# Four buffers of transposed probabilities with a later value product, and overflow tiles that reload their up weights by halves in one loop

## The chip, the cores and the metric

The kernel runs on one core of a Trainium2 chip. The time is that of one execution on the device, in microseconds; of several runs the median is given.

## What is computed

Two layers over 256 context and 512 latent tokens of width 1024, all in float32. In each layer a combined input projection feeds four head groups: a chunked gating MLP, a short convolution, grouped-query attention (GQA, 4 heads of 64) and multi-head latent attention (MLA, 4 heads of 96). Their outputs are normalised, projected and added; then comes a mixture of 16 experts, two for each token. Layer 0 computes all six tiles of 128 tokens, layer 1 only the four latent ones. The parts that matter here:

```python
def _attention(q, k, v, scale):
    s = jnp.einsum('bqhgd,bkhd->bhgqk', q, k).astype(jnp.float32) * scale
    p = jax.nn.softmax(s, axis=-1).astype(v.dtype)
    return jnp.einsum('bhgqk,bkhd->bqhgd', p, v)

# _hier_moe
gate, up = jnp.split(jnp.einsum('bld,edf->blef', h, w_up), 2, axis=-1)
return jnp.einsum('blef,efd->bld', jax.nn.silu(gate) * up * combine[..., None], w_down)
```

## The kernel before

Each engine has its own instruction stream, written out by hand, and the streams meet at semaphores. SP issues nearly all DMAs in the order of its stream.

**Attention.** For every tile of queries there are eight heads, in pairs; k counts the heads of a layer (48 in layer 0, 32 in layer 1). For head k TensorE makes the scores (`scores`, two banks of PSUM in turn), VectorE their maximum (`row_max`, L1433), ScalarE the exponential (`exp`, L1064) into one of two buffers PB, TensorE the transposes (L1683) into banks 4 and 5, VectorE (L1469) and ScalarE (L859) copy one half each into PT, one buffer for the even and one for the odd head of a pair. The value product of a pair (`values`) comes in TensorE's stream at the next even k, just before the transposes of head k; `out_evac` and `out_tp` turn the pair's result, `pair_out` divides it by the sums. So an iteration of TensorE is: scores(k+1); at even k the values of the pair before, at odd k its output transpose; transposes(k); in layer 0, at odd k, a share of layer 1's modulation (`mod1_columns`, `mod1_rows`). ScalarE's is: exp(k+1), at even k the copy of the value product's result, the copy of head k's transposes, in layer 0 at odd k the copies of the modulation. A few other jobs stand at fixed k (`LATE`, `SQUARES_AT`, `NORM_AT`).

**Experts.** 16 experts take 128 rows each, in three slots of weights and rows (`expert`). For each: eight transposes of the rows G, copies, eight accumulating products with the up weights (16 matmuls in the trace), silu and product, two transposes, the down product, copies to yo, and a store. What does not fit in 128 rows goes to overflow tiles, in slot 1, one after another, counted by a register v. Their steps are counted by the semaphore `step`, nine for a tile: transposes 1, copies 3, up product 4, silu 5, product 6, transposes 7, copy 8, down product 9. SP loads the first overflow tile as soon as expert 13's down product is done (L660 to L666), then stores experts 12 to 14 (`store_y`, L642), waits for slot 1's stores, and in layer 0 loads the small weights of layer 1 (`load_small`, L533 to L539), in layer 1 two tiles of the residual (L524). Then it stores expert 15 and waits for the stores of all slots. In a loop (L683 to L694) it reloads rows and up weights of the next tile after the up product, the down weights after the down product, and stores the tile. At the end it releases POOL with `end` (L700), which gathers the expert rows of each token (L758) for the combination.

Of the kernel before, what the change touches and what calls it, by code (L numbers as in the profile page):

```python
# [21 lines left out]
P = 128  # L22
# [85 lines left out]
def block_kernel(nc, consts, x, c, ctx, c_ctx, w_mod, b_mod, g_attn_norm, w_in, sgu_v_gain, sgu_w,  # L108
# [72 lines left out]
    LATE = {6: ("gqa", -2), 8: ("mla", -2), 10: ("gqa", -1), 12: ("mla", -1), 14: ("conv", 0)}  # L181
# [7 lines left out]
    with es:  # L189
# [68 lines left out]
        PT = [SC[2], SC[3]]  # L258
# [143 lines left out]
        STEP = dict(tp=1, ev=3, up=4, sg=5, a=6, aT=7, aTs=8, dn=9)  # L402
        STEPS = 9
        ov = {}
        for l in LAYERS:
            ov[l] = {s: sem(f"ov{l}_{s}") for s in ("up", "down", "g", "step", "yd", "ya", "st", "end")}
# [77 lines left out]
        def _(sp):  # L484
            def load_unit(u):
                kind, l, i = u
                n = UI[u]
                if before(n) is not None:
                    if l and units[before(n)][1] == 0 and n >= L0_UNITS:

                        sp.wait_ge(e_dn, NE)
                        sp.wait_ge(ov[0]["end"], 1)
# [72 lines left out]
            for l in LAYERS:  # L565
# [69 lines left out]
                for t in full(l)[:2]:  # L635
                    load_x("c", l, t)

# [19 lines left out]

                sp.wait_ge(r_pos, l + 1)
                v = nc.sync.value_load(ctl[0:1, 12:13], min_val=0, max_val=NOV)
                o = ov[l]  # L660
                sp.wait_ge(e_dn, NE * l + NE - 2)
                with sp.If(v > 0):
                    e = nc.sync.value_load(ctl[0:1, 0:1], min_val=0, max_val=NE - 1)
                    sp.dma_start(G[1], hsv[NE]).then_inc(o["g"], 16)
                    sp.dma_start(eup(1), w_up[l, e].rearrange("(k p) n -> p k n", p=P)).then_inc(o["up"], 16)
                    sp.dma_start(edn(1), w_down[l, e].rearrange("(k p) n -> p k n", p=P)).then_inc(o["down"], 16)  # L666
                for s in range(3):
                    store_y((NE - 1) // 3 - 1, s)
                sp.wait_ge(y_st[1], 16 * in_slot[1] * (l + 1))
                sp.sem_inc(o["st"], 16)  # L670
                if l == 0:

                    sp.wait_ge(lg_ok, fn(0, T - 1) + 1)
                    load_small(1)
                else:
                    for t in full(l)[2:]:
                        x_arrived(sp, "c", l, t - 2)
                        load_x("c", l, t)
                store_y((NE - 1) // 3, 0)
                for s in range(3):  # L680
                    sp.wait_ge(y_st[s], 16 * in_slot[s] * (l + 1))
                with sp.If(v > 0):
                    with sp.Fori(1, v) as i:  # L683
# [30 lines left out]
        def _(pool):  # L714
# [46 lines left out]
            for l in LAYERS:  # L761
# [85 lines left out]
                for s in range(3):  # L847
                    pool.wait_ge(y_st[s], 16 * in_slot[s] * (l + 1))
# [1420 lines left out]
```

## Time and profile before

| | |
|---|---|
| runs shown | 1572.52 us median of 3 (1571.57 to 1576.06) |
| profiled execution | 1563.72 us, span 1561.9 us, mean granted clock of TensorE 0.928 |
| TensorE busy | 1317.0 us (84%) |
| VectorE, ScalarE, POOL busy | 484.3, 378.1, 210.1 us |
| attention, layer 0 | about 302 to 450 us |
| experts, then 3 overflow tiles, layer 0 | 607 to 798, 798 to 856 us |
| attention, layer 1 | about 1096 to 1197 us |
| experts, then 2 overflow tiles, layer 1 | 1306 to 1498, 1498 to 1532 us |
| loads of up weights, 2048 KB each | 37, median 12.5 us from issue to landing |

A row of the timeline gives the start and the duration in us, the engine (PE is TensorE, PEld its weight load, DVE VectorE, ACT ScalarE, SPq the queue of DMAs that SP issues), the line, output and input, and how many instructions were merged; behind it in brackets the idle time before and what ended it. Most matmuls have line L1680 and most transposes L1683, since helpers record them: go by the names of the tiles.

### The profile page before, as it was taken

What the parts mean: (1) busy time and instruction counts of PE and PEld (TensorE: products, weight loads), DVE (VectorE), ACT (ScalarE), POOL (GpSimd) and SP (SyncE); (2) the same over time, 40 slices, a digit from 0 to 9 for tenths busy, and PEclk for the clock granted to TensorE, in tenths of its full rate; (3) what the DMA queues carried; (4) which work ended last, traced back from release to release, by engine and by line L of the source; (5) the groups of instructions that cost most, each with busy time, mean ns of one, the idle gap of its engine ahead of it and who ended that gap; (6) DMA issues with size and microseconds to landing.
All of it is one profiled execution on the core that took longest, in us unless ns stands there. A gap on an engine that the chain in (4) does not pass through costs nothing.

```text
span 1561.9 us, 16314 instructions
## 1 busy us (share of the span) xinstructions
PE 1317.0 (84%) x5828; PEld 729.1 (47%) x5828; DVE 484.3 (31%) x1096; ACT 378.1 (24%) x983; POOL 210.1 (13%) x389
## 2 busy tenths in 40 slices
PE   4898999999999954999976268899899965999971
PEld 2454545556665542444432134345665542444430
DVE  0341133445534450111110345134554550111114
ACT  2320121355533110111110222012554200111111
POOL 0250024400001002000000226034100101000001
PEclk8999999999999976999998579999999966999996
DMA  9997411654341127899874673001500126999874
GB/s 323 352 394 265 162 55 54 247 212 163 109 163 68 54 95 263 315 367 366 301 249 161 202 231 122 0 0 41 203 1 2 68 94 241 323 362 360 296 260 175
DMA packets 142314, 301.30 MB, mean 193 GB/s; under 512 B 10842, under 2 KB 33316, under 8 KB 142244
## 3 DMA queue, kind: packets, MB, share of 16 engines
q1 hardware_dynamic: 136144, 279.30, 50.3%
q0 software_dynamic: 5760, 20.97, 3.7%
q8 instruction: 43, 0.70, 0.2%
q14 instruction: 27, 0.22, 0.1%
q10 hardware_dynamic: 340, 0.10, 0.0%
HBM read 240.06 MB, written 60.29 MB: 192 GB/s over the span
## 4 chain that ended last, share of the span: by engine, by line
PE 75%; DMA 7%; DVE 5%; issue 3%; ACT 3%; POOL 2%; SPq 1%; ACTq 0%; DVEq 0%; POOLq 0%
PE ps L1680 66%; PE ps L1683 9%; DMA weights<-y_sorted,positions 2%; DMA weights<-in_w_expert_up 2%; DMA y_sorted<-h_transposed 1%; POOL h_sorted L842 1%; DVE scratch L1235 1%; DMA weights<-in_w_expert_down 1%; DMA h_sorted<-h_transposed,positions 1%; ACT h_transposed L961 1%; POOL weights L758 1%; DVE weights L1269 0%; DVE weights L1235 0%; POOL small L735 0%; DMA keys_values<-h_sorted 0%
## 5 line engine op out<-in xcount | busy, mean ns | idle before, releaser
L1680 PE MATMUL ps<-weights,keys_values 128*128 128x512 f32 x752 | 341.8, 608 | 21.3 <-DMA weights<-in_w_expert_up 14.0
L1680 PEld LDWEIGHTS ps<-weights,keys_values 128*128 128x128 f32 x752 | 144.9, 195 | 201.5 <-issue 195.1
L1680 PE MATMUL ps<-weights,h_transposed 128*128 128x512 f32 (+1 forms) x512 | 218.8, 582 | 17.4 <-ACT h_transposed L961 11.6
L1680 PEld LDWEIGHTS ps<-weights,h_transposed 128*128 128x128 f32 x512 | 99.2, 199 | 122.0 <-issue 118.9
L1680 PE MATMUL ps<-weights,scratch 128*128 128x512 f32 x296 | 133.9, 595 | 5.8 <-ACT scratch L859 5.8
L1235 DVE TENSOR_TENSOR scratch<-scratch,ps 128x256 f32<-128x256 f32 (+1 forms) x43 | 19.0, 446 | 338.2 <-ACT scratch L1175 221.1
L1683 PE MATMUL ps<-constants,scratch 128*128 128x128 f32 (+2 forms) x552 | 87.4, 280 | 42.9 <-ACT sgu_w_transposed L859 15.8
L1680 PE MATMUL ps<-h_transposed,weights 128*128 128x512 f32 (+1 forms) x288 | 109.2, 538 | 9.6 <-DVE y_conv L1235 7.9
L1683 PEld LDWEIGHTS ps<-constants,scratch 128*128 128x128 f32 (+2 forms) x552 | 63.0, 140 | 81.1 <-issue 32.7
L758 POOL DMA_INDIRECT weights<-y_sorted,positions x20 | 21.3, 1067 | 503.5 <-SPq L700 498.5
L1680 PE MATMUL ps<-keys_values,h_transposed 96*128 96x384 f32 (+3 forms) x288 | 86.9, 502 | 1.4 <-ACT broadcast_rows L859 1.4
L859 ACT ACTIVATE keys_values<-ps 128x512 f32<-128x512 f32 (+3 forms) x89 | 44.0, 494 | 181.2 <-PE ps L1683 139.9
L735 POOL TENSOR_TENSOR small<-small,constants 128x4 f32<-128x4 f32 (+3 forms) x86 | 85.7, 997 | 7.2
L1064 ACT ACTIVATE scratch<-ps,small 128x768 f32<-128x768 f32 (+1 forms) x80 | 65.2, 816 | 83.5 <-DVE small L1433 83.3
L1680 PEld LDWEIGHTS ps<-h_transposed,weights 128*128 128x128 f32 x288 | 55.6, 195 | 62.6 <-issue 60.4
L1433 DVE TENSOR_REDUCE small<-ps 128x1 f32<-128x768 f32 (+1 forms) x80 | 67.9, 850 | 51.1 <-PE ps L1680 50.4
L731 POOL TENSOR_SCALAR small<-small 128x4 f32<-128x4 f32 (+1 forms) x54 | 10.8, 200 | 533.4 <-ACT y_attention L1081 245.9
L1683 PE MATMUL ps<-constants,keys_values 128*128 128x128 f32 x296 | 40.3, 281 | 49.7 <-DMA keys_values<-h_sorted 47.4
L1680 PEld LDWEIGHTS ps<-weights,scratch 128*128 128x128 f32 x296 | 53.3, 190 | 60.9 <-issue 57.4
L859 ACT ACTIVATE scratch<-ps 128x384 f32<-128x384 f32 (+3 forms) x123 | 52.5, 428 | 86.0 <-PE ps L1680 62.9
L1680 PE MATMUL ps<-weights,y_norm_transposed 128*128 128x512 f32 x160 | 70.4, 593 | 0.0
L1175 ACT ACTIVATE scratch<-ps 128x256 f32<-128x256 f32 x32 | 12.3, 385 | 208.3 <-PE ps L1680 208.3
(182 smaller groups left out, 1386.8 us busy)
## 6 DMA issues: line engine op xcount, KB each, us to landing
weights<-in_w_expert_up SPq DMA_DIRECT2D x37, 2048.0 KB, 12.5
weights<-in_w_mod SPq DMA_DIRECT2D x24, 2048.0 KB, 8.4
weights<-in_w_expert_down SPq DMA_DIRECT2D x37, 1024.0 KB, 8.6
keys_values<-h_sorted SPq DMA_DIRECT2D x37, 512.0 KB, 7.3
y_sorted<-h_transposed SPq DMA_DIRECT2D x37, 512.0 KB, 7.7
h_sorted<-scratch SPq DMA_DIRECT2D x7, 2048.0 KB, 18.3
weights<-in_w_out SPq DMA_DIRECT2D x4, 2048.0 KB, 7.9
weights<-in_w_in SPq DMA_DIRECT2D x6, 1024.0 KB, 12.1
```

Of the source, the lines that this page charges most:

```text
L731: link(pool.tensor_scalar(ss, ss, inv, EPS, MUL, ADD))
L735: return pool.tensor_tensor(out, ss, half.to_broadcast([P, n]), ALU.pow)
L758: pool.indirect_dma_start(out=yg[b][a], out_offset=None, in_=ys, in_offset=bass.IndirectOffsetOnAxis(ap=posi[:, t, a:a + 1], axis=0)).then ...
L842: pool.indirect_dma_start(out=hs, out_offset=bass.IndirectOffsetOnAxis(ap=posi[:, t, a:a + 1], axis=0), in_=hTf[:, t, :], in_offset=None). ...
L859: return act.activation(out, in_, ACT.Copy)
L961: last = act.activation(hT[:, i, k, :], ps[0][:, k * P:(k + 1) * P], ACT.Identity, bias=modc[:, l, k, s:s + 1], scale=a1[:, l, k, s:s + 1])
L1064: act.activation(chunks(PB[w % 2], t), score(w, t), ACT.Exp, bias=nmax[:, u:u + 1], accum_out=esum[:, u:u + 1]).then_inc(s_p, 1)
L1175: act.activation(sg[s], UB[s][:, 0:FE], ACT.Silu).then_inc(e_sg, 1)
L1235: return dve.tensor_tensor(out, a, b, op)
L1433: dve.tensor_reduce(nmax[:, u:u + 1], score(w, t), AX.X if t < TC else AX.XY, ALU.max, negate=True).then_inc(s_mx, 1)
L1680: return pe.matmul(out, lhsT, rhs, start=start, stop=stop)
L1683: return pe.transpose(out, in_, ident[0:n, 0:n])
```

## The change

Attention: PT has four pairs of half buffers, the new ones in weights and tables that are idle then. A pair's value product comes at odd k, one head later, its output transpose and `pair_out` at the next even k; the copies of head k wait for the value product of two pairs ago. `LATE` moves by one, and in layer 0 the modulation moves to even k.

Overflow tiles: all of a tile's loads stand in one loop over the v tiles; the stores of experts 12 to 14 and, in layer 1, the residual's loads stand ahead of it. The rows are reloaded after the transposes, the up weights in two halves, each after its half of the up product, with a semaphore for each half; a tile has ten steps. ScalarE issues the store of expert 15 and those of the overflow tiles. POOL itself waits for them, with one multiplication ahead of the gathers, and `end` is gone. `load_small` of layer 1 moves ahead of the expert loop.

```diff
-    LATE = {6: ("gqa", -2), 8: ("mla", -2), 10: ("gqa", -1), 12: ("mla", -1), 14: ("conv", 0)}
+    LATE = {7: ("gqa", -2), 9: ("mla", -2), 11: ("gqa", -1), 13: ("mla", -1), 15: ("conv", 0)}
...
-        PT = [SC[2], SC[3]]
+        wqbf = wqb[:, :, :].rearrange("p k n -> p (k n)")
+        PT = [(v[:, 0:384], v[:, 384:768]) for v in (SC[2], SC[3], wqbf)]
+        PT += [(wsT[:, :, :].rearrange("p h n -> p (h n)")[:, 0:384], wkvb[:, 0:384])]
...
-        STEP = dict(tp=1, ev=3, up=4, sg=5, a=6, aT=7, aTs=8, dn=9)
-        STEPS = 9
+        PARTS = 2
+        STEPS = 10
+        STEP = {s: STEPS + n for s, n in dict(tp=1, ev=3, up0=4, up=5, sg=6, a=7, aT=8, aTs=9, dn=10).items()}
+        FREE = {s: STEP[s] - STEPS for s in ("tp", "up0", "up", "dn")}
...
# SP, ahead of the expert loop
+                if l == 0:
+                    sp.wait_ge(lg_ok, fn(0, T - 1) + 1)
+                    load_small(1)
...
# SP, behind the loads of expert 15
+                for s in range(3):
+                    store_y((NE - 1) // 3 - 1, s)
+                if l:
+                    for t in full(l)[2:]:
+                        x_arrived(sp, "c", l, t - 2)
+                        load_x("c", l, t)
                 sp.wait_ge(r_pos, l + 1)
                 v = nc.sync.value_load(ctl[0:1, 12:13], min_val=0, max_val=NOV)
                 o = ov[l]
+                sp.sem_inc(o["step"], STEPS)
                 sp.wait_ge(e_dn, NE * l + NE - 2)
                 with sp.If(v > 0):
...
+                    with sp.Fori(0, v) as i:
                         e = nc.sync.value_load(ctl[0:1, bass.ds(i, 1)], min_val=0, max_val=NE - 1)
...
+                        wu = w_up[l, e].rearrange("(k p) n -> p k n", p=P)
+                        sp.wait_ge(o["step"], i * STEPS + FREE["tp"])
                         sp.dma_start(G[1], hsv[i + NE]).then_inc(o["g"], 16)
...
+                        n = KT // PARTS
+                        sp.wait_ge(o["step"], i * STEPS + FREE["up0"])
+                        sp.dma_start(eup(1)[:, 0:n, :], wu[:, 0:n, :]).then_inc(o["up0"], 16)
+                        sp.wait_ge(o["step"], i * STEPS + FREE["up"])
+                        sp.dma_start(eup(1)[:, n:, :], wu[:, n:, :]).then_inc(o["up1"], 16)
+                        sp.wait_ge(o["step"], i * STEPS + FREE["dn"])
                         sp.dma_start(edn(1), w_down[l, e].rearrange("(k p) n -> p k n", p=P)).then_inc(o["down"], 16)
...
# POOL
+                o = ov[l]
+                pool.wait_ge(y_st[1], 16 * in_slot[1] * (l + 1))
+                pool.sem_inc(o["st"], 16)
+                v = nc.gpsimd.value_load(ctl[0:1, 12:13], min_val=0, max_val=NOV)
+                pool.wait_ge(o["st"], v * 16 + 16)
+                link(pool.tensor_tensor(mrs[:, 0:1], half, half, MUL))
...
# ScalarE, attention
-                    if k % 2 == 0 and k >= 2:
+                    if k % 2 and k >= 3:
                         out_evac(w // 2 - 1)
                     act.wait_ge(p_tp, w + 1)
-                    act.wait_ge(o_ps, w // 2)
-                    copy(PT[w % 2][:, nk // 2:nk], bank(5)[:, 0:nk // 2]).then_inc(p_eva, 1)
+                    if w >= 4:
+                        act.wait_ge(o_ps, w // 2 - 1)
+                    copy(PT[w % 4][1][:, 0:nk // 2], bank(5)[:, 0:nk // 2]).then_inc(p_eva, 1)
...
# ScalarE, behind the experts, and in the overflow loop
+                act.wait_ge(e_yd, NE * (l + 1) + 1)
+                act.wait_ge(e_ya, NE * (l + 1) + 1)
+                act.dma_start(ysv[NE - 1], yo[0]).then_inc(y_st[0], 16)
...
+                        act.wait_ge(o["ya"], i + 2)
+                        act.wait_ge(o["yd"], i + 2)
+                        act.dma_start(ysv[i + NE], yo[1]).then_inc(o["st"], 16)
...
# TensorE, attention
-                    if k % 2 == 0 and k >= 2:
+                    if k % 2 and k >= 3:
...
                         values(w // 2 - 1)
-                    if k % 2 and k >= 3:
+                    if k % 2 == 0 and k >= 4:
...
-                        out_tp(w // 2 - 1)
+                        out_tp(w // 2 - 2)
...
-                    if l == 0 and k % 2:
+                    if l == 0 and k % 2 == 0:
...
# TensorE, overflow tile
-                        pe.wait_ge(o["up"], i * 16 + 16)
-                        for k in range(KT):
-                            last = mm(bank(2), GT[1][:, k, :], eup(1)[:, k, :], k == 0, k == KT - 1)
-                        last.then_inc(o["step"], 1)
+                        for c in range(PARTS):
+                            pe.wait_ge(o[f"up{c}"], i * 16 + 16)
+                            for k in range(c * KT // PARTS, (c + 1) * KT // PARTS):
+                                last = mm(bank(2), GT[1][:, k, :], eup(1)[:, k, :], k == 0, k == KT - 1)
+                            last.then_inc(o["step"], 1)
```

## Rows read from the trace of the kernel before

**Rows 1.** The profile's page: the span and its instructions.

```profile
span 1561.9 us, 16314 instructions
```

**Rows 2.** Waits of TensorE, layer 1's attention, 1108 to 1185: us, times, longest.

```profile
PE ps L1680 <- issue: 6.6, 13, 0.8
```

**Rows 3.** Timeline, layer 1's attention: start, us, engine, line, out<-in, count, idle before.

```profile
1174.44 0.92 PE L1680 MATMUL ps<-keys_values,h_transposed 64*128 64x384 f32 x4
...
1175.46 0.82 PE L1683 MATMUL ps<-constants,scratch 128*128 128x128 f32 x6
...
1176.20 0.92 PE L1680 MATMUL ps<-keys_values,h_transposed 64*128 64x384 f32 x4
...
1176.40 0.90 ACT L1064 ACTIVATE scratch<-ps,small 128x768 f32<-128x768 f32 x1 [1.36 <-DVE small L1433]
...
1177.29 0.48 ACT L859 ACTIVATE scratch<-ps 128x384 f32<-128x384 f32 x1
...
1177.87 1.53 PE L1680 MATMUL ps<-scratch,keys_values 128*64 128x128 f32 x24 [0.75 <-issue]
...
1184.00 1.53 PE L1680 MATMUL ps<-scratch,keys_values 128*64 128x128 f32 x24 [0.44 <-issue]
```

**Rows 4.** Waits of TensorE, latent part of layer 0's attention, 350 to 446.

```profile
PE ps L1683 <- DVE scratch L1469: 0.4, 1, 0.4
```

**Rows 5.** Windows: us, busy (x) per engine, then PEclk, DMA share, GB/s.

```profile
798.00:860.00 62.00, 41.33 (x102) 18.25 (x102) 5.41 (x9) 5.89 (x12) 0.00 (x0) 0.88 0.51 172
...
802.00:804.00 2.00, 2.00 (x3) 0.72 (x3) 0.00 (x0) 0.00 (x0) 0.00 (x0) 0.50 0.66 200
```

**Rows 6.** Timeline, overflow tiles of both layers: products on TensorE and one copy.

```profile
800.25 8.83 PE L1680 MATMUL ps<-weights,keys_values 128*128 128x512 f32 x16 [0.78 <-DVE keys_values L1665]
...
811.10 3.67 PE L1680 MATMUL ps<-weights,scratch 128*128 128x512 f32 x8 [0.66 <-ACT scratch L859]
...
815.68 0.69 DVE L1665 COPY keys_values<-ps 128x512 f32<-128x512 f32 x1
...
821.68 8.54 PE L1680 MATMUL ps<-weights,keys_values 128*128 128x512 f32 x16 [6.04 <-DMA weights<-in_w_expert_up]
...
841.11 8.80 PE L1680 MATMUL ps<-weights,keys_values 128*128 128x512 f32 x16 [4.31 <-DMA weights<-in_w_expert_up]
...
1499.76 7.13 PE L1680 MATMUL ps<-weights,keys_values 128*128 128x512 f32 x16 [0.78 <-DVE keys_values L1665]
...
1517.10 8.80 PE L1680 MATMUL ps<-weights,keys_values 128*128 128x512 f32 x16 [3.64 <-DMA weights<-in_w_expert_up]
```

**Rows 7.** Timeline, SP's queue at the overflow tiles (issue times of DMAs).

```profile
780.61 0.34 SPq L664 DMA_DIRECT2D keys_values<-h_sorted  x1
...
782.26 11.41 SPq L642 DMA_DIRECT2D y_sorted<-h_transposed  x3
...
810.83 0.36 SPq L687 DMA_DIRECT2D keys_values<-h_sorted  x1
...
1481.40 11.80 SPq L642 DMA_DIRECT2D y_sorted<-h_transposed  x3
```

**Rows 8.** Lines L664 and L665, first overflow tile: its rows, its up weights.

```profile
DMA to landing us min/median/max: 3.5/3.5/3.5
...
DMA to landing us min/median/max: 9.9/9.9/9.9
```

**Rows 9.** Chain of waits: two stores of expert or tile outputs.

```profile
782.77 13.29 DMA y_sorted<-h_transposed
...
856.62 2.65 DMA y_sorted<-h_transposed
```

**Rows 10.** Timeline, SP's queue at expert 0 of layer 0.

```profile
604.82 1.05 SPq L524 DMA_DIRECT2D x_tile<-x_mid  x2
...
618.67 0.36 SPq L648 DMA_DIRECT2D keys_values<-h_sorted  x1
```

**Rows 11.** Timeline, POOL: an operation on 128x1.

```profile
873.31 0.57 POOL L735 TENSOR_TENSOR small<-small,constants 128x1 f32<-128x1 f32 x1
```

More of the change, by code:

```diff
@@ L398, in block_kernel @@
         y_st = [sem(f"expert_stored{s}") for s in range(3)]
-        STEP = dict(tp=1, ev=3, up=4, sg=5, a=6, aT=7, aTs=8, dn=9)
-        STEPS = 9
+        PARTS = 2
+        STEPS = 10
+        STEP = {s: STEPS + n for s, n in dict(tp=1, ev=3, up0=4, up=5, sg=6, a=7, aT=8, aTs=9, dn=10).items()}
+        FREE = {s: STEP[s] - STEPS for s in ("tp", "up0", "up", "dn")}
         ov = {}
         for l in LAYERS:
-            ov[l] = {s: sem(f"ov{l}_{s}") for s in ("up", "down", "g", "step", "yd", "ya", "st", "end")}
+            ov[l] = {s: sem(f"ov{l}_{s}") for s in ("up0", "up1", "down", "g", "step", "yd", "ya", "st")}
         c_in = [sem(f"comb_in{b}") for b in range(T - TC)]
@@ L667, in _ @@
[L667 to L683, printed above, removed]
+                    with sp.Fori(0, v) as i:
                         e = nc.sync.value_load(ctl[0:1, bass.ds(i, 1)], min_val=0, max_val=NE - 1)
-                        j = i - 1
-                        sp.wait_ge(o["step"], j * STEPS + STEP["up"])
+                        wu = w_up[l, e].rearrange("(k p) n -> p k n", p=P)
+                        sp.wait_ge(o["step"], i * STEPS + FREE["tp"])
@@ L844, in _ @@
                 pool.wait_ge(sc_done, 16 * 2 * (lastf + 1))
+                o = ov[l]
[4 more added lines that the diff above has]
+                link(pool.tensor_tensor(mrs[:, 0:1], half, half, MUL))
                 for s in range(3):
                     pool.wait_ge(y_st[s], 16 * in_slot[s] * (l + 1))
-                pool.wait_ge(ov[l]["end"], 1)
                 for t in full(l)[:2] if l == 0 else full(l):
@@ L1994, in values @@
                     for k in range(nk // P):
+                        hf, c = divmod(k, nk // P // 2)
                         for a in range(2):
+                            probs = PT[(2 * p + a) % 4][hf]
                             vv = vC[:, k, (u + a) // 2 * HD:((u + a) // 2 + 1) * HD] if u < HEADS \
                                 else vD[:, k, (u + a - HEADS) * HD:(u + a - HEADS + 1) * HD]
-                            last = mm(bank(6)[a * HD:(a + 1) * HD, 0:P], vv, PT[a][:, k * P:(k + 1) * P], k == 0, k == nk // P - 1)
+                            last = mm(bank(6)[a * HD:(a + 1) * HD, 0:P], vv, probs[:, c * P:(c + 1) * P], k == 0, k == nk // P - 1)
                     last.then_inc(o_ps, 1)
@@ L2030, in _ @@
                         scores(k + 1)
-                    if k % 2 == 0 and k >= 2:
+                    if k % 2 and k >= 3:
                         if l == 0:
-                            pe.wait_ge(mod_sb, 12 + k // 2)
-                            pe.wait_ge(mod_cols, 12 + k // 2 - 1)
+                            pe.wait_ge(mod_sb, 12 + k // 2 + 1)
+                            pe.wait_ge(mod_cols, 12 + k // 2)
                         values(w // 2 - 1)
-                    if k % 2 and k >= 3:
+                    if k % 2 == 0 and k >= 4:
                         if late == "gqa":
@@ L2065, in _ @@
                     last.then_inc(p_tp, 1)
-                    if l == 0 and k % 2:
+                    if l == 0 and k % 2 == 0:
                         if k // 2:
@@ L2069, in _ @@
                         mod1_rows(k // 2)
+                out_tp((w0 + nw) // 2 - 2)
                 merge_tp(tl[0])
```

24 lines of the change are left out of this document (5 added, 19 removed).

## The prediction

> **What bounds the kernel now.** I read the page first for the profiled execution: a span of 1561.9 us [rows 1], 1563.72 us in all, 8.80 us below the median of 1572.52 of the runs shown. The sum below is made against the profiled execution and carried over to the median. TensorE is nearly always busy, so a gain has to come out of its own idle time. Two stretches of it are touched.
>
> First the attention of layer 1. The waits of TensorE there [rows 2] show 6.6 us in 13 waits, all just ahead of a value product. The timeline [rows 3] shows why. ScalarE's copy of the odd head's probabilities runs from 1177.29 to 1177.77, since the exponential of the next head (1176.40) stands ahead of it in ScalarE's order; the value product starts at 1177.87 and was idle 0.75 before. In a pair of MLA heads the idle time is 0.44 (row 1184.00). In the latent part of layer 0's attention the same view shows one wait of 0.4 in 96 us [rows 4]: there the layer-1 modulation products stand between the transposes and the value product and cover the copy.
>
> Second the overflow tiles, three in layer 0 and two in layer 1 (37 loads of up weights, 16 of each layer are experts). In 798 to 860 TensorE is busy 41.33 of 62 us [rows 5]. The products of a later tile's up weights wait 6.04, 4.31 and 3.64 us for the reload [rows 6], and each is at 1.2 GHz at its start: it takes 8.54 to 8.83 us where the one at 1499.76 takes 7.13; the granted clock at 802 to 804 is 0.50 [rows 5].
>
> **Attention, layer 1.** The value product of a pair moves behind the next scores, one head later, and reads probabilities copied two heads ago, so its wait goes. 15 of 16 pairs had one (the last product comes after the loop); 15 x 6.6/13 = 7.6 us. What is late next? The transposes of head k need the copy of head k-1, which in ScalarE's order follows exp(k). From scores(k) at 1174.44 to the end of that copy at 1177.77 it is 3.33 us. On TensorE there will be, from scores(k) to transposes(k) of an even head: the scores themselves (0.85), the value product of 1.53, the odd head's transposes (0.74, 1175.46 to 1176.20), the next scores and the output transpose (1.02, 1174.44 to 1175.46). That is 4.1 us, 0.8 more than needed, so no new stall in steady state. At the start, with no value product until the fourth head, the transposes of the third wait about 1 us for its exponential (estimate: 3.33 less the 0.85 + 0.74 + 0.85 that are left between them). Sum -6.6; bounds -8.5 (all idle time, none at the start) and -2.
>
> **Attention, layer 0.** Same products in the same cycle, shifted by a head together with the modulation products, so no latent stall to remove [rows 4]. The start costs half a microsecond, and at the end the value product of the pair before the last now follows a modulation product whose row copy it waits for. +0.8; bounds -1 and +2.
>
> **Overflow, later tiles.** Before, from the end of one up product to the end of the next: 809.08 to 830.22 = 21.14, to 849.91 = 19.69, and in layer 1 1506.89 to 1525.90 = 19.01; 59.8 in all [rows 6]. In the first also 1.75 us between product end and the row reload at 810.83 [rows 7] as SP first waited for the store of expert 15, which it had issued late, behind the small weights; both are off SP's way afterwards. Afterwards the first half is reloaded when its half product is done, the second at the end. Half of 2 MB takes 3 to 3.5 us after the start-up: of the first tile's transfers the rows landed 3.5 and the up weights 9.9 us after issue, issued 0.54 later [rows 8], so 2 MB took 7.0. A half thus lands about 5.5 after its issue. From a product's end it is 5.7 to the end of the down product (809.08 to 814.77) and 1.7 for transposes and copy (to 816.38), and ScalarE's part below adds 0.3: 7.7 to the next product. The first half is issued 3.6 before that end and has 11.3; the second has 7.7 and the 3.6 of the other half product, 11.3 as well. So no wait for weights is left, and TensorE's own chain is the period: 7.13 + 5.7 + 2.0 = 14.8. The 2.0 is 1.7 and 0.3, because ScalarE now issues the tile's store (0.34 to 0.36 each on SP [rows 7]) ahead of its copy of the next tile's rows. Three times 14.8 is 44.5: -15.3. If the clock drops in each, 1.7 more: -10.2. At 800.25 it dropped after an idle time of only 0.78, at 1499.76 after the same 0.78 it did not [rows 6], so I take half, -12.8. Bounds -15.5 and -8. "TensorE: Matmul & The Clock Gate" in the Trainium skill (What's actually happening) says that activity releases the throttle; by that alone the shorter gaps would keep 2.4 GHz and this term would be -15.3. The row at 800.25 speaks for some drops in spite of it.
>
> **Overflow, first tile.** This is the price. Before, SP issued its loads at 780.61, when expert 13 was done [rows 7]. Now they stand behind the stores of experts 12 to 14, the last issued by 793.67 (1493.20 in layer 1, and there two loads of the residual, 0.4 each, come too). For two register loads, branch and loop I take 1.5 us, an estimate under the 1.75 from 809.08 to 810.83, which held a branch, a loop and one load besides the store's landing. So the rows are issued at 795.2, 14.6 later. They land at 798.7, in time; the first half at 802.3, the second at 805.8, both at 3.5 us a half. The half products then run 802.4 to 806 and 806 to 809.6 at full clock, to 811.3 with a drop, against 809.08: +0.5 or +2.2, and with some share for expert 15's store I take +1.8. In layer 1 the residual's 1 MB (3.5 less what ran before) and 0.8 us go ahead: halves at 1503.7 and 1507.2, end 1510.8 or 1512.5 against 1506.89: +4.7. Sum +6.5; bounds +1 and +10. That the transfers land in the order of issue is what the sum needs; for it: store 13, issued right behind 3.5 MB, took 13.29 us where one alone takes 2.65 [rows 9]. Expert 15's store comes from ScalarE at about 798.2, while the halves are under way, and no row of before shows two such queues at work. The page "DMA: Bandwidth & Descriptors" of the Trainium skill (Issuing engines are not separate DMA queues) has the DMAs of both run on the same 16 engines and interleave. By that rule the 512 KB go between the halves, the second comes 1.3 us later in each layer, and the sum would be about 2 us less of a gain, an estimate: 1563.4.
>
> **Small things.** Layer 1's small weights, 12 issues of about 0.45, move to 605.9, where SP is next needed at 618.67 [rows 10]: 12.8 us cover 5.4. Uncovered, they would delay expert 3's reload, and that is not used before experts 1 and 2 are done: 0, bound +1. POOL takes over the last wait, a hop less (-0.1), and gets a multiplication ahead of the gathers, on the path in both layers: 0.2 to 0.6 for 128x1, nearest row 0.57 [rows 11]; with its chain +0.5 each, +1.0. The extra semaphore step per tile lies inside TensorE's product: 0.
>
> **Sum.** -6.6 + 0.8 - 12.8 + 6.5 + 1.0 = -11.1: 1563.7 to 1552.6 profiled, 1572.5 to 1561.4 by the median.
>
> **Rivals.** (a) The attention gains nothing: the wait moves to the transposes of even heads. For it: copy and exponential keep their order. Against: 4.1 against 3.3 us. It would give -4.5, 1568.0. Chance 0.10.
> (b) The halves do not do what they say: they share the rings and land together, as late as the whole did, 9.9 us after issue. In later tiles 11.3 us still cover that. In the first tile both halves come at 795.7 + 9.9 = 805.6 and the product ends near 813.5 (+4.5); in layer 1, with 1 MB more ahead, 1508.5 and 1516.5 (+9.6). That is 14.1 instead of 6.5: -3.5, 1569.0. For it: all are issued within 2 us. Against: rows and up weights landed 7.0 apart. Chance 0.11.
> (c) Slower: the new wait stands in layer 0's attention. ScalarE's copies of the modulation rows come, after the shift, right before the exponential of the odd head and the copy that an even head's transposes need. Against: before, the same copies were as near, mirrored. If each of 24 pairs waited 0.8 us there, and layer 1 gained nothing as in (a), it is +19.2 on -5.3: +13.9, 1586.4. It decides from 0.4 us for a pair on, where the sum passes the +4.7 that count. Chance 0.06.
>
> **How the numbers follow.** The forecast has 0.73, its own range by the bounds (not all at one end at once) 1552 to 1568. 0.3%, 4.7 us, is what a measurement of this kernel can tell from no change. (a) and (b) lie within it, but (a) at its edge, and I give 0.06 of them to faster: faster 0.79, same 0.15, slower 0.06. The range holds (a) and (b), with 2 us above (b) for its bounds, and leaves (c) out: 1551 to 1571.
>
> **What would show it.** Attention right: in layer 1 the value products start without idle time, GQA pairs come 0.75 us closer, MLA pairs 0.44, and the wait row of [rows 2] is gone; wrong if the transposes have it instead. Overflow right: the later up products lie about 15 to 16.5 us apart, with no wait for a half; the first tile's rows are issued near 795.2 and its up product shows a wait before or within it. Wrong, if the first tile's end comes over 10 us later than now, or a second half is waited for in later tiles. The clock term: 0.50 or 1.00 at the start of each up product.

## The result, and the profile after

The changed kernel takes 1560.89 us, the median of five runs (1556.59 to 1563.71), against 1572.52 for the kernel before; the ratio is 0.9922 [0.9899, 0.9945]. A second comparison on another chip gave 1560.73 against 1572.40, ratio 0.9946 [0.9917, 0.9975] (a ratio with its interval is not the quotient of the medians). So the change is worth 8 to 12 us, near the forecast of 11.1. But the forecast reached this number with one term far off, outside its own bounds, and others that made up for a part of it.

The profiled execution of the changed kernel was the slowest of its five, that of the kernel before was 8.8 us under its median; both have the same span [rows 1]:

```profile
span 1561.9 us, 16348 instructions
```

So the totals of the two profiles say nothing, and the stages have to be measured one by one, each from one landmark on TensorE to the next.

| stage, us | before | after | difference | forecast |
|---|---|---|---|---|
| layer 1's attention, first scores to first output product | 100.43 | 92.14 | -8.3 | -6.6 |
| layer 0, first scores to expert 0's transposes | 305.01 | 306.12 | +1.1 | +0.8 |
| first overflow tile, end of expert 15's down product to end of the up product, layer 0 / 1 | 11.84 / 10.11 | 19.18 / 19.11 | +16.3 | +6.5 |
| three later overflow tiles, up product to up product | 59.84 | 45.76 | -14.1 | -12.8 |
| last down product to first gather, both layers | 4.56 + 4.53 | 4.61 + 4.58 | +0.1 | +1.0 |
| sum | | | -4.9 | -11.1 |

The rest of the two spans differs by +4.9 in stages that the change does not touch (+1.9 of it ahead of layer 0's attention). The first tile was also slower in this execution than in the second one of the changed kernel, the yardstick below, which has +13.1 there; with that in its place the sum is -8.1. The remaining 3 us up to the medians' 11.6 are not accounted for by stages.

**Attention of layer 1.** The waits of TensorE in 1100 to 1190 (us, times, longest):

```profile
PE ps L1687 <- ACT scratch L1057: 1.4, 1, 1.4
PE ps L1687 <- ACT scratch L852: 0.9, 1, 0.9
...
PE ps L1687 <- ACT mla_w_qb_s L852: 0.3, 1, 0.3
```

The row of 6.6 us in 13 waits [rows 2] is gone. What is left is at the two ends: the 1.4 was there before, the 0.9 is the new wait of the third head's transposes, which the forecast had at about 1 us, the 0.3 is at the last head. The timeline of TensorE shows the value product without an idle time in brackets, now behind the next scores, where [rows 3] had 0.75:

```profile
1106.28 0.85 PE L1687 MATMUL ps<-constants,scratch 128*128 128x128 f32 x6 [0.91 <-ACT scratch L852]
1106.96 1.46 PE L1684 MATMUL ps<-keys_values,h_transposed 96*128 96x384 f32 x4
1108.35 1.53 PE L1684 MATMUL ps<-scratch,keys_values 128*64 128x128 f32 x24
1109.81 0.88 PE L1687 MATMUL ps<-constants,scratch 128*128 128x128 f32 x6
```

From value product to value product a GQA pair now takes 4.87 us instead of 5.69, an MLA pair 5.61 instead of 6.13. That is 0.82 and 0.52, each 0.07 or so more than the idle time that the wait view had shown.

**Overflow tiles.** The timeline of TensorE, products of layer 0's three tiles:

```profile
798.04 3.70 PE L1684 MATMUL ps<-weights,scratch 128*128 128x512 f32 x8 [0.74 <-ACT scratch L852]
803.63 1.09 PE L1687 MATMUL ps<-constants,keys_values 128*128 128x128 f32 x8 [1.89 <-DMA keys_values<-h_sorted]
810.95 9.97 PE L1684 MATMUL ps<-weights,keys_values 128*128 128x512 f32 x16 [6.22 <-DMA weights<-in_w_expert_up]
...
829.08 7.13 PE L1684 MATMUL ps<-weights,keys_values 128*128 128x512 f32 x16 [1.59 <-ACT keys_values L852]
...
844.31 7.13 PE L1684 MATMUL ps<-weights,keys_values 128*128 128x512 f32 x16 [1.53 <-ACT keys_values L852]
```

The later tiles do what was forecast: no wait for weights, 15.29, 15.23 and (layer 1) 15.24 us from product to product, all at 7.13, that is at 2.4 GHz. The first tile does not. Its up product ends at 820.92, 19.18 us behind the down product above it, where it was 11.84. SP's queue in the same stretch, and two answers of the view of DMA issues for single issues (KB, us to landing), the first half at 801.04 and the down weights and ScalarE's store at 802.3 and 802.5:

```profile
800.42 0.36 SPq L681 DMA_DIRECT2D keys_values<-h_sorted  x1
801.04 0.41 SPq L684 DMA_DIRECT2D weights<-in_w_expert_up  x1
801.69 0.38 SPq L686 DMA_DIRECT2D weights<-in_w_expert_up  x1
802.32 0.37 SPq L688 DMA_DIRECT2D weights<-in_w_expert_down  x1
```

```profile
weights<-in_w_expert_up SPq DMA_DIRECT2D x1, 1024.0 KB, 9.8
...
weights<-in_w_expert_down SPq DMA_DIRECT2D x1, 1024.0 KB, 13.8
y_sorted<-h_transposed ACTq DMA_DIRECT2D x1, 512.0 KB, 9.3
```

The second half took 11.9. The two halves, the down weights and ScalarE's store land between 810.8 and 816.1, the two halves 2.8 us apart. A half that is reloaded in a later tile, with little beside it, lands 5.3 to 5.5 us after its issue here. The rows came late too: in layer 0 their transposes waited 1.89 us for them, in layer 1 4.30, but the first half came later still. The clock adds its part; windows of TensorE's busy time, PEclk, DMA share and GB/s:

```profile
806.00:808.00 2.00, 0.00 (x0) 0.00 (x0) 0.00 (x0) 0.00 (x0) 0.00 (x0) 0.62 0.95 325
808.00:810.00 2.00, 0.00 (x0) 0.00 (x0) 0.00 (x0) 0.00 (x0) 0.00 (x0) 0.50 1.03 412
810.00:812.00 2.00, 1.05 (x2) 0.57 (x3) 0.00 (x0) 0.00 (x0) 0.00 (x0) 0.50 1.06 416
812.00:814.00 2.00, 2.00 (x4) 0.94 (x3) 0.00 (x0) 0.00 (x0) 0.00 (x0) 0.50 1.03 421
814.00:816.00 2.00, 2.00 (x3) 0.68 (x2) 0.00 (x0) 0.00 (x0) 0.00 (x0) 0.50 0.52 211
816.00:818.00 2.00, 2.00 (x5) 0.91 (x4) 0.00 (x0) 0.00 (x0) 0.00 (x0) 0.82 0.08 31
```

TensorE stands still, the granted clock goes to 0.50 (1.2 GHz), and the product that follows takes 9.97 us instead of 7.13. The clock alone explains that: from 810.95 to about 816.7 the product runs at half speed, which costs 2.9 us. It never waits for its second half, which had landed at 813.6, while the last eight of its sixteen matmuls run from 817.3 on. The waits of TensorE in 806 to 821 (us, times, longest) have only the one ahead of the product:

```profile
PE ps L1684 <- DMA weights<-in_w_expert_up: 6.2, 1, 6.2
```

### The profile page after: what moved, and what is told of

The parts are those of the page before. It is cut to its first block, busy times and chain, and to the rows that moved or that the text cites. A ratio compares the mean times of both kernels' runs of the same rounds, so it can differ in the third digit from the quotient of the medians.

```text
span 1561.9 us, 16348 instructions
## 1 busy us (share of the span) xinstructions
PE 1320.2 (85%) x5828; PEld 731.1 (47%) x5828; DVE 484.3 (31%) x1096; ACT 376.1 (24%) x983; POOL 209.8 (13%) x391
## 4 chain that ended last, share of the span: by engine, by line
PE 72%; issue 11%; DVE 5%; DMA 4%; ACT 3%; POOL 2%; POOLq 0%; ACTq 0%; DVEq 0%
PE ps L1684 63%; PE ps L1687 9%; DMA weights<-y_sorted,positions 2%; POOL h_sorted L830 1%; DVE scratch L1237 1%; DMA h_sorted<-h_transposed,positions 1%; ACT h_transposed L954 1%; POOL weights L746 1%; DVE weights L1271 0%; DVE weights L1237 0%; POOL small L723 0%; DMA keys_values<-h_sorted 0%; DMA y_sorted<-h_transposed 0%; ACT y_attention L932 0%; DVE small L1435 0%
## 5 line engine op out<-in xcount | busy, mean ns | idle before, releaser
L719 POOL TENSOR_SCALAR small<-small 128x4 f32<-128x4 f32 (+1 forms) x54 | 10.7, 198 | 525.8 <-ACT y_attention L1074 238.9
L1687 PEld LDWEIGHTS ps<-constants,keys_values 128*128 128x128 f32 x296 | 35.4, 147 | 58.7 <-issue 50.9
```

What stands on the lines that cost most here:

```text
L719: link(pool.tensor_scalar(ss, ss, inv, EPS, MUL, ADD))
L1687: return pe.transpose(out, in_, ident[0:n, 0:n])
```

## The experiments

**The two parts alone.** Attention only: the kernel before with the hunks on PT, `LATE`, the copies, value products and modulation. Overflow only: with all the others.

> Only the attention's part: four buffers of transposed probabilities and the later value product; the overflow tiles stay as before. Theory T (stage lengths of the two profiles: layer 1's attention -8.3, layer 0's +1.1): about -7.2 us against the kernel before, 1565.3 by the median, ratio 0.9954. Rival R (the overflow part carries the gain of the medians, -11.6, as the prediction's sum had it with -5.3 for the attention): -5 us or less, ratio 0.997 or above. In the profile both want layer 1's attention near 92 us from its first scores to its first output product.

Measured: ratio 0.9960 [0.9933, 0.9987] (1563.93 against 1570.36 us), -6.4 us. Layer 1's attention took 92.15 us. The profile shows the mechanism and the size of the attention's term; the ratio alone could not, as its interval holds 0.997 of rival R too. (The forecast had -5.8 for the attention in both layers; the -5.3 in the text above is what it had for the overflow part.)

> Only the overflow tiles' part (loop over all tiles, half-wise reloads, stores by ScalarE, layer 1's small weights earlier); the attention stays as before. Theory T (stage lengths of the two profiles: first tile +7.3 and +9.0, three later tiles -14.1 together, the stage from the end of expert 15 to the first gather +2.4 in all): between 0 and +3 us against the kernel before, ratio 1.000 to 1.002. Rival R (what the medians say, -11.6, less what the attention gives): -4 to -6 us, ratio 0.996 to 0.9975. Then one of the two profiles that were compared showed a stage longer or shorter than it usually is.

Measured: ratio 0.9987 [0.9964, 1.0009], -2.1 us with an interval that holds 0. The two parts add to -8.5. The stage from expert 15 to the first gather came to -1.4 in both layers together: later tiles again 15.2 us apart, the first tile 16.06 and 18.38. So the overflow part, which the forecast had at -5.3 with POOL, gives little: the first tile eats what the later ones gain.

**Buffers without the new order.**

```diff
-        PT = [SC[2], SC[3]]
+        PT = [(v[:, 0:384], v[:, 384:768]) for v in (SC[2], SC[3], wqbf)]
+        PT += [(wsT[:, :, :].rearrange("p h n -> p (h n)")[:, 0:384], wkvb[:, 0:384])]
...
-                    act.wait_ge(o_ps, w // 2)
+                    if w >= 4:
+                        act.wait_ge(o_ps, w // 2 - 1)
```

> The kernel before with the four buffers of transposed probabilities alone: the value product stays where it was, one head after its pair; the overflow tiles as before. Theory T (the idle 6.6 us came from the order: the product waits for the odd head's copy of the same head, which stands behind the next exponential on ScalarE, whatever buffer it goes to): no gain, within 1 us of the kernel before in layer 1's attention (about 100 us from first scores to first output product), the wait row of 6.6 us still there. Rival R (it came from buffers: the copy waits until a buffer is free): the 8 us of the attention-only kernel are there with the buffers alone.

Measured: ratio 1.0012 [0.9990, 1.0035]; layer 1's attention 100.40 us, and in 1094 to 1200 TensorE waits (us, times, longest):

```profile
PE ps L1684 <- issue: 7.9, 15, 0.9
```

Buffers alone give nothing; the order gives the gain. By the order of the streams they are needed so that the product can come a head later; the new order without them was not run.

**The first tile's loads ahead of the stores.** In the changed kernel, SP issues the first tile's rows, halves and down weights as soon as expert 13's down product is done, and the loop starts with the second tile:

```diff
+                with sp.If(v > 0):
+                    e = nc.sync.value_load(ctl[0:1, 0:1], min_val=0, max_val=NE - 1)
+                    wu = w_up[l, e].rearrange("(k p) n -> p k n", p=P)
+                    n = KT // PARTS
+                    sp.dma_start(G[1], hsv[NE]).then_inc(o["g"], 16)
+                    sp.dma_start(eup(1)[:, 0:n, :], wu[:, 0:n, :]).then_inc(o["up0"], 16)
+                    sp.dma_start(eup(1)[:, n:, :], wu[:, n:, :]).then_inc(o["up1"], 16)
+                    sp.dma_start(edn(1), w_down[l, e].rearrange("(k p) n -> p k n", p=P)).then_inc(o["down"], 16)
                 for s in range(3):
                     store_y((NE - 1) // 3 - 1, s)
...
-                    with sp.Fori(0, v) as i:
+                    with sp.Fori(1, v) as i:
```

> The changed kernel, but the loads of the first overflow tile are issued where the kernel before had them, when expert 13 is done and ahead of the stores of experts 12 to 14; the loop of reloads begins with the second tile. Theory T (first tile late because its loads start after the stores, +7.3 and +9.0): both first tiles back to 10 to 12 us from the end of expert 15 to the end of the up product, -14 to -16 us against the changed kernel, about 1546 to 1548 us, ratio 0.983 to 0.985 to the kernel before. Rival R (the loads ahead of the stores push these back, and through the slot's last wait the store of tile 1's slot, or the clock stays low through the first tile anyway): only -4 to -8 us, ratio near 0.988.

Measured: 1546.00 us, ratio 0.9829 [0.9797, 0.9861]. First tiles 11.89 and 10.11 us, as before the change. The timeline of TensorE, layer 0:

```profile
806.21 1.09 PE L1695 MATMUL ps<-constants,keys_values 128*128 128x128 f32 x8 [1.11 <-DVE h_transposed L1658]
808.16 8.83 PE L1692 MATMUL ps<-weights,keys_values 128*128 128x512 f32 x16 [0.86 <-ACT keys_values L860]
```

By the first tiles that is 13.0 and 16.3 us less than in the two profiles of the changed kernel, the whole price of the place, and it answers rival R: the stores behind the loads cost nothing that shows, though the clock fell here too (8.83). It did so after a gap of 0.86 us, and not in layer 1 after one of 0.79 (7.13).

**The same, behind two of the three stores.**

```diff
                 load_expert(NE - 1, 0)
+                for s in range(2):
+                    store_y((NE - 1) // 3 - 1, s)
...
-                for s in range(3):
-                    store_y((NE - 1) // 3 - 1, s)
+                store_y((NE - 1) // 3 - 1, 2)
```

> The kernel with the early first tile, but its loads are issued behind the stores of experts 12 and 13 and ahead of that of expert 14. Theory T (what the changed kernel pays is SP's wait for expert 14's output, the only one of the three that is not ready yet): nearly all of the gain of the early first tile is kept, the first tile's up product within 1 us of it (11 to 13 us from the end of expert 15 to its end), ratio 0.982 to 0.985. Rival R (512 KB each of two stores ahead of the halves cost as well): first tile 2 to 4 us later in each layer, ratio 0.986 to 0.989.

Measured: 1547.36 us, ratio 0.9855 [0.9800, 0.9910]; first tiles 10.23 and 10.11 us. The rows go out at 788.77, and the store of expert 14 at 799.33. The ratio lies between the two theories, and the first tiles decide for T. So in layer 0, of the stretch that the change puts ahead of the loads, the part that costs is one wait, that for expert 14's output, about 10 us. In layer 1 this run moves the residual's loads behind the first tile's as well, so there the two are not told apart.

**A whole reload.** In the changed kernel, the up weights come in one transfer when the up product is done, and both halves of the product wait for it:

```diff
-                        sp.wait_ge(o["step"], i * STEPS + FREE["up0"])
-                        sp.dma_start(eup(1)[:, 0:n, :], wu[:, 0:n, :]).then_inc(o["up0"], 16)
                         sp.wait_ge(o["step"], i * STEPS + FREE["up"])
-                        sp.dma_start(eup(1)[:, n:, :], wu[:, n:, :]).then_inc(o["up1"], 16)
+                        sp.dma_start(eup(1), wu).then_inc(o["up0"], 16)
```

> The changed kernel, but the up weights of an overflow tile are reloaded in one transfer of 2 MB when its product is done; the product still counts in two halves. Theory T (the halves are what frees the later tiles): the whole lands 7 to 10 us after issue, against 7.7 to 8.1 us until the next product needs it, so each of the three later tiles waits 0 to 2 us and may lose the clock for 1.7: +2 to +10 us against the changed kernel, ratio to the kernel before 0.994 to 0.998. Rival R (what shortened the later tiles is that the store's wait is no longer ahead of the row reload and SP's whole queue; halves are worth nothing): later periods within 0.5 us of 15.2, ratio as the changed kernel's, 0.992. First tile: T has it as late as now or up to 2 us later, its product then without an inner wait.

Measured: ratio 1.0011 [0.9991, 1.0031], above T's range; against the two ratios of the changed kernel the halves are worth 10 to 14 us. The later products, timeline of layer 0:

```profile
831.69 8.80 PE L1682 MATMUL ps<-weights,keys_values 128*128 128x512 f32 x16 [2.52 <-DMA weights<-in_w_expert_up]
...
849.54 7.10 PE L1682 MATMUL ps<-weights,keys_values 128*128 128x512 f32 x16 [2.48 <-DMA weights<-in_w_expert_up]
```

Up product to up product it is 17.88, 16.15 and 16.28 us, 50.3 in all. Of the 14.1 us that the later tiles gained, 59.8 - 50.3 = 9.5 come from the rest (rows reloaded early, no stores on SP's way), 50.3 - 45.8 = 4.5 from the halves. The other gain of the halves is in the first tile, 42.4 us here in both layers against 38.3 in the first profile of the changed kernel and 35.0 in the second: its 2 MB land 12.6 us after issue in layer 0 and 11.2 in layer 1, and with halves the product starts on the first of them. Together that is 8.6 to 11.9 us, the size of what the ratios say.

**What makes the halves late.** First SP holds the down weights back until the second half has landed, and with them, as it issues in order, all that follows, the rows of the next tile too; then those rows are also made to wait for the next half product, which for the first tile adds nothing; and the changed kernel runs again as a yardstick.

```diff
                         sp.wait_ge(o["step"], i * STEPS + FREE["dn"])
+                        sp.wait_ge(o["up1"], i * 16 + 16)
                         sp.dma_start(edn(1), w_down[l, e].rearrange("(k p) n -> p k n", p=P)).then_inc(o["down"], 16)
```

```diff
-                        sp.wait_ge(o["step"], i * STEPS + FREE["tp"])
+                        sp.wait_ge(o["step"], i * STEPS + FREE["up0"])
                         sp.dma_start(G[1], hsv[i + NE]).then_inc(o["g"], 16)
...
-                        sp.wait_ge(o["step"], i * STEPS + FREE["up0"])
```

> The changed kernel, but SP issues a tile's down weights (1 MB) only when the second half of its up weights has landed. Theory T (the first tile's halves land 9.8 and 11.9 us after issue, where a lone half takes 5.3, since all transfers under way share the DMA engines, the later ones too): both halves of the first tile land 1.5 to 3 us earlier after their issue, the up product ends that much sooner in each layer, down weights late but covered or with a wait of 1 to 2 us: -1 to -5 us against the changed kernel. Rival R (transfers are served in the order of issue, and the halves are late because of what was issued ahead of them, the stores and the rows): landings as in the changed kernel within 0.5 us, time the same or up to 3 us more through the down weights.

> The changed kernel, but neither a tile's down weights (until the second half has landed) nor the rows of the next tile (until the first half product is done) are issued while its halves are under way. Theory T (all transfers under way share the engines): second half of the first tile lands at 9 us instead of 10.3 to 11.9 after its issue, -2 to -4 us in all against the changed kernel. Rival R (the transfers issued later take nothing from the halves; what takes long is the start of each transfer and what was issued ahead): second half again 10 to 11 us after issue, no gain.

> The changed kernel itself once more, as a yardstick on this chip and for how far the first tile's stage varies from one execution to another. Theory T (the landing of the first tile's halves varies with what happens to be under way): first half 7 to 10 us after its issue, ratio to the kernel before 0.992 to 0.995. Rival R (the 9.8 us of the first profile is the rule): 9.5 to 10 again.

| layer 0 / layer 1 | first half lands after, us | second half | expert 15 to end of up product | ratio |
|---|---|---|---|---|
| changed kernel, first profile | 9.8 / 8.7 | 11.9 / 10.7 | 19.18 / 19.11 | 0.9922 |
| changed kernel again | 7.6 / 9.1 | 10.8 / 11.1 | 16.11 / 18.93 | 0.9946 |
| overflow part only | 7.4 / 8.3 | 10.8 / 10.3 | 16.06 / 18.38 | 0.9987 |
| down weights held | 7.2 / 8.3 | 10.5 / 10.3 | 16.08 / 18.91 | 0.9946 |
| rows of the next tile held too | 7.2 / 8.4 | 10.9 / 10.3 | 15.96 / 18.86 | 0.9901 |

I had T, that the transfers issued behind take their share, and it fell. With nothing from SP behind them the halves land 0.1 us later to 0.8 earlier than in the yardstick, but no more than 0.4 earlier than in the overflow-only run, where nothing is held, and the stage is the same as in the yardstick within 0.2 us. (The last ratio, 0.9901 [0.9865, 0.9937], overlaps that of the yardstick, and the stage that was changed shows no gain.) The page "DMA: Bandwidth & Descriptors" of the Trainium skill (Issuing engines are not separate DMA queues) has DMAs of all issuers interleave on the same engines. The only other transfer beside them, ScalarE's store, lands 7.9 to 9.3 us after its issue in these runs, where one alone took 2.65 [rows 9], and in the first profile it landed at 811.8, before the second half at 813.6 and the down weights at 816.1, which SP had issued before it; both agree with the rule. What it takes from the halves was not measured by itself. Windows of the last run, as above, from its first half's issue at 814.40 to its landing at 821.6:

```profile
818.00:819.00 1.00, 0.35 (x4) 0.11 (x1) 0.61 (x1) 0.60 (x1) 0.00 (x0) 1.00 0.93 250
819.00:820.00 1.00, 0.00 (x0) 0.00 (x0) 0.08 (x1) 0.00 (x0) 0.00 (x0) 0.77 0.80 174
...
821.00:822.00 1.00, 0.28 (x1) 0.32 (x2) 0.00 (x0) 0.00 (x0) 0.00 (x0) 0.50 1.06 424
```

For a part of that time the DMA engines are 0.80 to 0.93 busy and move 174 to 250 GB/s, against the 424 GB/s that follow. What stays without a cause: this slow stretch, that a half of 1 MB, issued 0.6 us behind 512 KB of rows, takes 7.2 at the least, and that the first profile had 9.8.

**Stores back on SP.** In the kernel with the early first tile, SP issues the store of tile i-1 at the end of its turn for tile i, and ScalarE's two waits and the store go:

```diff
+                        store_ov(i - 1, i + 1)
+                    store_ov(v - 1, v + 1)
...
-                        act.wait_ge(o["ya"], i + 2)
-                        act.wait_ge(o["yd"], i + 2)
-                        act.dma_start(ysv[i + NE], yo[1]).then_inc(o["st"], 16)
```

> The kernel with the early first tile, but an overflow tile's store is issued by SP at the end of its loop again, where SP has nothing else to do, instead of by ScalarE ahead of its copy of the next tile's rows. Theory T (the store's issue on ScalarE delays the copy): the wait ahead of a later tile's up product falls from 1.5 to 1.6 us to about 1.2 to 1.3, the period from 15.24 to 14.9, -1 us in all against the kernel with the early first tile, which its interval can't tell from 0. Rival R (DVE's half of the copy ends as late): no change of the period.

Measured: 1542.61 us, ratio 0.9820 [0.9781, 0.9860]. The profile tells it better than the time. ScalarE in the changed kernel, then TensorE here:

```profile
827.69 0.38 ACTq L1217 DMA_DIRECT2D y_sorted<-h_transposed  x1
828.43 0.60 ACT L852 ACTIVATE keys_values<-ps 128x512 f32<-128x512 f32 x1 [1.09 <-DVE keys_values L1669]
```

```profile
816.20 7.13 PE L1697 MATMUL ps<-weights,keys_values 128*128 128x512 f32 x16 [0.78 <-DVE keys_values L1682]
```

The wait ahead of the product falls from 1.5 to 0.78, the period from 15.24 to 14.48: three times 0.76, more than the 0.3 of the issue. ScalarE had waited for VectorE's copy of the tile's result before it could issue the store, and only then copied the rows.

**Transposes of the next rows in the gap.** TensorE transposes the next tile's rows right behind the up product, and ScalarE and VectorE copy them during the down product:

```diff
# TensorE, between the up product and the transposes of the activation
+                        if more:
+                            rows_ov(i + 2, 0)
...
+                    rows_ov(1, 1)
+                    with pe.Fori(1, v) as i:
+                        tile_(i - 1, True)
+                    tile_(v - 1, False)
```

> Early first tile, stores by SP, and the rows of the next overflow tile are transposed on TensorE directly behind a tile's up product, in the gap while ScalarE and DVE make the activation, and copied before the down product ends. Theory T (TensorE's own chain sets the period, 7.13 + 5.7 + 1.04 + 1.6 with the loads covered): the period falls from 15.24 to 13.0 to 13.5 for each of the three later tiles, -5 to -7 us against the kernel with the early first tile, 1539 to 1541 us, ratio 0.979 to 0.980. Rival R (the reloads become the bound: the second half, issued at a product's end, is needed 9.4 us later): the period stays above 14.3 and a wait for a half of the up weights shows, gain under 3 us.

Measured: 1536.12 us, ratio 0.9791 [0.9747, 0.9835]. Periods 12.80, 14.23 and 12.81 us. The timeline of TensorE:

```profile
809.20 1.04 PE L1719 MATMUL ps<-constants,keys_values 128*128 128x128 f32 x8
810.29 0.44 PE L1719 MATMUL ps<-constants,scratch 128*128 128x128 f32 x2
811.21 3.70 PE L1716 MATMUL ps<-weights,scratch 128*128 128x512 f32 x8 [0.47 <-ACT scratch L868]
815.04 7.13 PE L1716 MATMUL ps<-weights,keys_values 128*128 128x512 f32 x16
823.65 1.09 PE L1719 MATMUL ps<-constants,keys_values 128*128 128x128 f32 x8 [1.48 <-DMA keys_values<-h_sorted]
```

The up product follows the down product without a gap; the 14.23 holds a wait of 1.48 for rows that SP issued only at 818.15, behind the store. This version beats both kernels, by 35 us against the one before (1570.91 on the same chip) and, by the ratios, by 21 to 24 against the changed one.

## Why the prediction came out as it did

- **Attention, layer 1** (-6.6, measured -8.3): right in mechanism, 1.7 short. The wait at the start came to 0.9 where about 1 was taken. Each pair came 0.07 us closer than its idle time, 15 pairs 1.1; and a wait of 0.59 at the last head, outside the stretch of [rows 2], went too, against a new one of 0.3. Rival (a) is ruled out: no even head's transposes wait in steady state.
- **Attention, layer 0** (+0.8, measured +1.1): near the forecast, on one profile of before; the waits for the modulation's row copy went from 1.1 to 2.0 us in all. The clock can hide such a term: the stage took 308.8 us in the overflow-only run, whose attention is the old one, at a granted clock of 0.87 in 300 to 340 where the two compared profiles have 1.00. The run with the early first tile, at 0.87 too, took 309.9, again +1.1. Rival (c), +19.2, is ruled out.
- **Later tiles** (-12.8, measured -14.1): the covers held. The period of 14.8 was 15.24, since ScalarE's store costs 0.76 and not 0.3, and the clock term of 1.7 a tile, taken half, was nothing: in all profiles with halves every later product takes 7.13. The rule that activity releases the throttle ("TensorE: Matmul & The Clock Gate" in the Trainium skill, What's actually happening) was the better guide here: with gaps of 0.8 to 1.6 us no later product was slowed. It does not hold everywhere in this kernel. Windows of TensorE in layer 0's attention, from the run with the down weights held (us, busy, PEclk, DMA share, GB/s):

```profile
310.00:320.00 10.00, 10.00 (x57) 0.55 0.66 224
320.00:330.00 10.00, 10.00 (x56) 0.50 0.50 189
```

  From 290 to 312 TensorE idled for 0.9 us at a time at most, and then it was busy all the while. And gaps of 0.8 to 0.9 in front of the first tile's product went both ways, 8.83 and 7.13.
- **First tile** (+6.5, bounds +1 to +10): the step that failed. Measured +16.3, and +13.1 in the yardstick, both outside the bounds. (The sign named for it, an end over 10 us later, was not reached in either layer: +7.3 and +9.0.) The place was seen, and priced too low. Take layer 0 of the yardstick, from the end of expert 15's down product: the rows were issued 1.33 us ahead of it where 2.04 was forecast (from the end of the store's issue at 797.34 to the rows at 799.59 is 2.25, where 1.5 was taken), +0.7. The first half landed 7.6 us after its issue instead of 6.5, +1.1. The product took 9.06 from its start instead of 7.2, +1.9, as the clock had fallen to 0.50 during the wait ahead of it and its first 3.9 us ran at 1.2 GHz. On the +0.5 that the forecast had at full clock that makes +4.2, of the +4.3 measured there. The second half landed 10.8 after its issue instead of 9.4, 1.4 more, near the 1.3 that the prediction had estimated for ScalarE's store in between, but this cost nothing, as it was there before its matmuls came up. In layer 1, behind the residual, the rows were issued 0.1 us ahead instead of 1.3, the first half landed after 9.1 instead of 7.6, and the product took 9.19 instead of 7.1: +4.8 on the +3.9 at full clock, measured +8.8. That the rows land in time failed as well (waits of 2.1 and 3.8 us), hidden behind the first half. The sum had three MB in a row at 3.5 us each, from a difference of two landings of other sizes [rows 8]; what the case needed was the landing of 1 MB in a crowd.
- **Rival (b)** is what came true in size: +14.1 forecast, +13.1 and +16.3 measured, but not by its mechanism: the halves land late, yet 2.7 to 4.1 us apart, as the forecast's 3.5 had it, and not together, and starting on the first is worth something, as the whole reload shows. A first half that was less late than it had it, together with later issues and the clock, gave about the same sum, by chance.
- **POOL and the tail** (+1.0, measured +0.1): the multiplication takes 0.19 and its chain hides in the hop that was saved. **Small weights** (0): nothing shows.
- The total is right because rival (b)'s +7 to +10 met -1.7, -1.3 and -0.9 in other terms, and because an execution of this kernel varies by 5 us and more. The profiled execution with the down weights held was 14.0 us longer than the yardstick's, and 9.6 of that lie between layer 0's first scores and expert 0's transposes (315.6 against 306.0), where the two kernels have the same instructions and the clock was granted as shown above. So the closeness of the sum is luck; the signs of the terms can be carried on.

## What to carry to other kernels

When a loop is tidied up by folding its first iteration in, look at what that iteration's loads are now queued behind: here one wait of some 10 us for a result that was not ready cost as much as the later iterations gained. Price a cold group of transfers by the landing of such a group, not by bytes over a rate, and add the clock: the product behind the long wait took 1.9 to 2.8 us more than at 2.4 GHz. And a wait that always names the neighbour's last copy can be cured by moving the consumer one step later; here extra buffers alone did nothing.

## What was not expected of the hardware

- A 1 MB transfer landed 5.2 to 5.5 us after issue in the later tiles of the changed kernel's two profiles, with little beside it, 6.8 and 8.9 as the first and second of a pair issued at 788.37 and 788.95 with the stores around, and 7.2 to 9.8 and 10.3 to 11.9 in the first tile; one of 2 MB there took 12.6 and 11.2. Holding back 1.5 MB that was issued behind them changed the stage by at most 0.2 us.
- The granted clock does not follow from the gap ahead of a product alone: 0.78 to 0.90 us of idle time were followed by 8.83 or by 7.13 us for the same product. In layer 0's attention it was 0.50 for 10 us in which TensorE was busy without a pause, in two of thirteen profiles.
- In the run with the rows held too, the DMA engines moved 174 to 250 GB/s in two microseconds in which they were 0.80 to 0.93 busy, and 424 GB/s soon after, at 1.06.
- With addresses from a register SP issued four DMAs 0.61 to 0.66 us apart in the first tile.
